# First expert product as 416 moving tokens and 128 stationary tokens, with small reorderings in mixer and cross attention

**Profiler page.** The page is one execution under the profiler, slowest core; times in us unless marked ns, Lnnn a source line. Parts: engine busy times, 40 slices in busy tenths (PEclk is TensorE's granted clock), DMA queues, the critical chain, the costliest instruction groups (busy, mean ns, idle before and its releaser), DMA issues.

```text
span 1965.7 us, 38363 instructions
## 1 busy us (share of the span) xinstructions
PE 1933.4 (98%) x13968; PEld 1899.0 (97%) x13968; DVE 1383.0 (70%) x2499; ACT 804.8 (41%) x1354; POOL 1080.6 (55%) x821
## 2 busy tenths in 40 slices
PE   8999998999999999999999999999999999999998
PEld 8999998998999999999999999999999999999997
DVE  6664666445598999999996911133358999999997
ACT  6544544334434533444444433343333333333332
POOL 1342344314334776677677677500078888888860
PEclk9999999999999999999999999999999999999998
DMA  7454423222463344344444444655579999999992
GB/s 270 143 175 155 155 92 105 76 86 67 140 194 125 110 136 133 131 131 131 137 134 136 134 131 131 233 179 185 172 260 365 387 385 388 390 386 387 384 395 104
DMA packets 186966, 391.30 MB, mean 199 GB/s; under 512 B 31600, under 2 KB 100880, under 8 KB 186768
## 3 DMA queue, kind: packets, MB, share of 16 engines
q1 hardware_dynamic: 146064, 306.22, 45.2%
q0 software_dynamic: 40832, 84.26, 11.7%
HBM read 322.25 MB, written 68.09 MB: 199 GB/s over the span
## 4 chain that ended last, share of the span: by engine, by line
PE 93%; DVE 3%; ACT 2%; DMA 1%; issue 1%; POOL 0%; DVEq 0%; ACTq 0%; SPq 0%
PE bank L1023 29%; PE bank L1025 29%; PE bank L1024 29%; PE bank L1435 1%; PE bank L1339 1%; PE bank L1367 1%; DMA wring<-in_w_x 1%; PE bank L1130 1%; PE bank L1099 1%; DVE h_lo L2528 0%; POOL h_lo L822 0%; DVE h_lo L2085 0%; DVE memn_lo L2149 0%; DVE sq_sum L2075 0%; DVE yT L2649 0%
## 5 line engine op out<-in xcount | busy, mean ns | idle before, releaser
L1023 PE MATMUL bank<-h_hi,u_hi 128*128 128x272 f32 x3056 | 888.2, 291 | 9.1 <-POOL h_lo L822 3.6
L1025 PE MATMUL bank<-h_hi,u_lo 128*128 128x272 f32 x3056 | 885.5, 290 | 0.0
L1024 PE MATMUL bank<-h_lo,u_hi 128*128 128x272 f32 x3056 | 880.2, 288 | 0.0
L1023 PEld LDWEIGHTS bank<-h_hi,u_hi 128*128 128x128 f32 x3056 | 576.7, 189 | 15.1 <-issue 7.9
L1024 PEld LDWEIGHTS bank<-h_lo,u_hi 128*128 128x128 f32 x3056 | 577.3, 189 | 0.4
L1025 PEld LDWEIGHTS bank<-h_hi,u_lo 128*128 128x128 f32 x3056 | 575.8, 188 | 0.0
L897 POOL DMA_INDIRECT scratch_gates<-total,gidx x384 | 442.7, 1153 | 169.3 <-issue 115.1
L1921 ACT ACTIVATE u_hi<-wring 128x1024 fp32r<-128x1024 f32 x271 | 286.7, 1058 | 346.6 <-PE bank L1025 299.2
L2428 DVE TENSOR_TENSOR u_lo<-wring,u_hi 128x1024 fp32r<-128x1024 f32 x252 | 307.3, 1221 | 153.0 <-ACT u_hi L1921 125.1
L813 POOL TENSOR_TENSOR u_lo<-wring,u_hi 128x1024 fp32r<-128x1024 f32 x65 | 162.9, 2510 | 333.2 <-ACT u_hi L1602 183.3
L1023 PE MATMUL bank<-w_hi,u_hi 128*128 128x384 f32 x1016 | 339.5, 334 | 0.0
(11 more groups left out here) (349 smaller groups left out, 2012.7 us busy)
## 6 DMA issues: line engine op xcount, KB each, us to landing
wring<-in_u SPq DMA_DIRECT2D x128, 512.0 KB
wring<-in_v SPq DMA_DIRECT2D x128, 512.0 KB
scratch_act<-actb SPq DMA_DIRECT2D x128, 272.0 KB, 2.1
scratch_gates<-zeros SPq DMA_DIRECT2D x64, 384.0 KB, 5.0
g<-scratch_gates SPq DMA_DIRECT2D x32, 768.0 KB, 4.8
a<-scratch_act SPq DMA_DIRECT2D x31, 768.0 KB
wring<-in_w_in SPq DMA_DIRECT2D x28, 512.0 KB, 3.7
wring<-in_w_x SPq DMA_DIRECT2D x24, 512.0 KB, 5.0
```

Of the source, the lines that this page charges most:

```text
L1023: pe.matmul(out, whi, xhi, start=first, stop=False)
L1024: pe.matmul(out, whi, xlo, start=False, stop=False)
L1025: return pe.matmul(out, wlo, xhi, start=False, stop=last)
```

**Old kernel.**

| quantity | value |
|---|---|
| median of 3 runs | 1965.84 us (1965.65 to 1967.37) |
| time of the profiled execution | 1967.53 us |
| span of its profile | 1965.7 us |
| TensorE busy | 1933.4 us (98%) |
| VectorE busy | 1383.0 us (70%) |
| GpSimd busy | 1080.6 us (55%) |
| ScalarE busy | 804.8 us (41%) |
| TensorE in the first expert product, 645 to 1418 us | busy 772.48 of 773.00 us, granted clock 1.00 |
| TensorE in the second expert product, 1418 to 1950 us | busy 532.00 of 532.00 us, granted clock 1.00 |

**Task.**

```python
x = x + mixed @ w_out
x = x + cross_attn(rmsnorm(x, g_cross), mk, mv, w_xq, w_xo)
x = x + peer(rmsnorm(x, g_ffn), w_pq, pk1, pk2, u_tab, v_tab)

def peer(...):                         # per block of tokens
    q = hb @ w_pq                      # 8 heads, two half keys each
    v1, i1 = top_k(s1, 16); v2, i2 = top_k(s2, 16)
    sc, pos = top_k(v1 + v2, 16)       # e: the experts chosen
    gate = softmax(sc)
    act = gelu(einsum('tpkd,td->tpk', u_tab[e], hb))
    return einsum('tpk,tpkd->td', gate * act, v_tab[e])
```

**Patch.** The 544 tokens are put in another order once, before the first expert product: 384 prompt tokens, the 32 sample tokens, then the last 128 prompt tokens. Each tile of experts is multiplied with the first 416 tokens moving, into one PSUM bank. After two tiles, the last 128 tokens are stationary and the two tiles of u move together, 256 columns. GELU, stores and the gather's addresses follow this layout, and the high halves of two tiles are made together. In the mixer, the last head's part of the output product goes chunk by chunk, one table load and one high half move, and VectorE instead of GpSimd makes one low half at the start. In cross attention the first head's queries are scaled in two halves. In the product keys one scatter step moves, and the pace at which VectorE puts low halves between its top-16 steps is 4.35 instead of 4.6.

```diff
+NF = ND + TS
+E_ALL = KEYS * KEYS
...
-LOW_EVERY = 4.6
-HALVES_AT = 16
+LOW_EVERY = 4.35
+HALVES_AT = 15
...
+        act_flat = d["act"].rearrange("g j p t -> (g j p t)")
+        act_cells = act_flat.rearrange("(n one) -> n one", one=1)
+        act_dense = act_flat[0:E_ALL * NF].rearrange("(g j p t) -> g j p t", j=GROUP, p=P, t=NF)
+        act_tokens = act_flat[E_ALL * NF:E_ALL * T].rearrange("(p g r k) -> g r p k", g=KEYS // GROUP, r=2, p=P)
...
+            def store_pair(g, k):
+
+                sp.wait_ge(pair_taken, g * 2 + (k + 1))
+                sp.dma_start(act_tokens[g, k], actp[:, k]).then_inc(pair_stored, 16)
+
+            def pairs_before(g, j):
+
+                if j == 0:
+                    store_pair(g - 1, 1)
+                elif j == 2:
+                    store_pair(g, 0)
...
-                sp.dma_start(d["act"][g, j], actb[:, j]).then_inc(act_stored[j], 16)
+                sp.dma_start(act_dense[g, j], actb[:, j]).then_inc(act_stored[j], 16)
+                if not pooled or j:
+                    pairs_before(g, j)
...
-            pool.wait_ge(lo_ready, 3)
+            pool.wait_ge(lo_ready, block_number(0, QR) + 1)
             pool.wait_ge(mlo_ready, 1)
-            pool.wait_ge(scaled, SCALED_FIRST)
-            of_head(0, QR)
             of_head(0, KR)
...
-                    pe.wait_ge(mixed_low, len(MIXED_EARLY))
-                    begin_output(N_WO, 0, 0, MIXED_EARLY, hs, MIXED_BANK)
+                    begin_by_chunk(MIXED_EARLY[:3])
...
-                    begin_output(N_WO, 0, 1, MIXED_EARLY, hs, MIXED_BANK)
+                    begin_by_chunk(MIXED_EARLY[3:])
...
-                    begin_output(N_WO, 1, 0, MIXED_EARLY[:4], hs, MIXED_BANK)
+                    begin_output(N_WO, 1, 0, MIXED_EARLY, hs, MIXED_BANK)
...
+            def begin_by_chunk(chunks):
+
+                halves_ready(N_WO)
+                for c in chunks:
+                    pe.wait_ge(mixed_low, MIXED_EARLY.index(c) + 1)
+                    for h in range(2):
+                        product(bank[MIXED_BANK[0, h]][:, 0:HT], 0, c, h, c == 0, False, hs)
...
+                    if first and t == 2:
+                        pe.wait_ge(xq_ready, 4)
...
-                pe.wait_ge(xq_ready, i * 2 + 2)
+                pe.wait_ge(xq_ready, 2 if first else i * 2 + 4)
...
-                if pooled and j == 0:
-                    pe.wait_ge(unit_taken, NPQ * 2 + 2)
-                    as_split(bank[2:4], 0, HALVES_FIRST, unit_done, hs)
-                else:
-                    for h in range(2):
-                        unit(g * GROUP + (NPQ + j), j, h, j)
+                pe.wait_ge(unit_taken, (g * GROUP + (NPQ + j)) * 2 + 2)
+                out = bank[2 + j % 2][:, 0:NF]
+                for c in range(C):
+                    if pooled and j == 0:
+                        pe.wait_ge(xl_ready, HALVES_FIRST + c + 1)
+                    m = passes(out, us[0][j][:, c], us[1][j][:, c], hs[0][:, c, 0:NF], hs[1][:, c, 0:NF],
+                               c == 0, c == C - 1)
+                m.then_inc(tile_done, 1)
+
+            def token_products(g, k, pooled):
+
+                if not pooled:
+                    pe.wait_ge(pair_taken, g * 2 + (k - 1))
+                hi, lo = (us01, us23)[k]
+                for c in range(C):
+                    m = passes(bank[k][:, 0:2 * P], hs[0][:, c, NF:T], hs[1][:, c, NF:T], hi[:, 0:2, c], lo[:, 0:2, c],
+                               c == 0, c == C - 1)
+                m.then_inc(unit_done, 4)
 
             for j in range(GROUP):
                 first_products(0, j, True)
                 if j == 0:
                     key_scores(1, 8 * PH, 4 * PH + 4, PH)
+                if j % 2:
+                    token_products(0, j // 2, True)
...
-                act.activation(table, eps[:, 0:1], ACT.Sqrt)
-
                 act.wait_ge(pv_taken, (i + 1) * NT + 2)
                 act.activation(sqo[:], od[:], ACT.Square).then_inc(dsq_ready, 1)
+                act.activation(table, eps[:, 0:1], ACT.Sqrt)
...
+                act.wait_ge(tile_done, g * GROUP + (j + 1))
+                act.wait_ge(act_stored[j], (g + 1) * 16)
+                act.activation(actb[:, j], bank[2 + j % 2][:, 0:NF], ACT.Gelu).then_inc(unit_taken, 2)
+
+            def pair_highs(g, k):
+
+                for j in (2 * k + 1, 2 * k + 2):
+                    next_high(g, j)
+
+            def pair_gelu(g, k):
+
+                act.wait_ge(unit_done, g * 8 + (4 + 2 * NPQ + 4 * k + 4))
+                act.wait_ge(pair_stored, g * 32 + (16 * k + 16))
+                act.activation(actp[:, k], bank[k][:, 0:2 * P], ACT.Gelu).then_inc(pair_taken, 1)
 
             def groups(g, n):
                 with act.Fori(0, n) as i:
-                    for j in range(GROUP):
-                        activations(i + g, j)
+                    for k in range(2):
+                        gelu(i + g, 2 * k)
+                        gelu(i + g, 2 * k + 1)
+                        pair_highs(i + g, k)
+                        pair_gelu(i + g, k)
...
             scale_values_half(2 + 5, 0)
+            scale_values_half(2 + 5, 1)
             dve.wait_ge(rms_ready, NORM_MEM + 1)
             step.link(dve.reciprocal(rmc[:], rmc[:]))
             for t in range(2):
                 diagonal(vr[:, t], P, rmc[:, t:t + 1])
-            scale_values_half(2 + 5, 1)
             for c in range(2, C):
                 low_of_memory(c)
+            dve.wait_ge(hi_ready, block_number(0, QR) + 1)
+            dve.tensor_tensor(us[1][HALF_SLOT[QR]], wring[:, S_QR], us[0][HALF_SLOT[QR]].bitcast(F32),
+                              ALU.subtract).then_inc(lo_ready, 1)
...
-            inverse_rms(NORM_CROSS)
+            dve.wait_ge(rms_ready, NORM_CROSS + 1)
+            for h in range(2):
+                step.link(dve.reciprocal(rms[:, half(h)], rms[:, half(h)]))
+                dve.wait_ge(x_taken, h + 3 + 2)
+                for b, raw in enumerate((qrT, krT)):
+                    dve.tensor_tensor(xqT[:, b, half(h)], raw[:, half(h)], rms[:, half(h)], ALU.mult).then_inc(xq_ready, 1)
...
-                dve.scalar_tensor_tensor(out=hx[c], in0=xT[:, c], scalar=gains[:, NORM_FFN, c:c + 1], in1=rms[:],
-                                         op0=ALU.mult, op1=ALU.mult).then_inc(hx_ready, 1)
+                for to, of in ((slice(0, ND), slice(0, ND)), (slice(ND, NF), slice(TP, T)), (slice(NF, T), slice(ND, TP))):
+                    a = dve.scalar_tensor_tensor(out=hx[c][:, to], in0=xT[:, c, of], scalar=gains[:, NORM_FFN, c:c + 1],
+                                                 in1=rms[:, of], op0=ALU.mult, op1=ALU.mult)
+                a.then_inc(hx_ready, 1)
```

More of the change, by code:

```diff
@@ L240, in encoder_step @@
         act_stored = [sem(f"act_stored{j}") for j in range(GROUP)]
+        tile_done, pair_taken = sem("tile_done"), sem("pair_taken")
+        pair_stored = sem("pair_stored")
         gate_ready = sem("gate_ready")
@@ L254, in encoder_step @@
         sf_ready, sq_pooled = sem("sf_ready"), sem("sq_pooled")
-        ys_ready, xs_added, sqs_ready, sums_s_ready, rms_s_ready = (
-            sem("ys_ready"), sem("xs_added"), sem("sqs_ready"), sem("sums_s_ready"), sem("rms_s_ready"))
+        xs_added, sqs_ready = sem("xs_added"), sem("sqs_ready")
         halves = Plan(nc, plan.end)
@@ L325, in encoder_step @@
         spare = Plan(nc, plan.start_of["wring"] + 4 * 4 * C * P)
-        actb = spare.place("actb", [P, GROUP, T])
+        actb = spare.place("actb", [P, GROUP, NF])
+        actp = spare.place("actp", [P, 2, 2 * P])
         fold = spare.place("fold", [P, NG])
@@ L357, in encoder_step @@
         tokf = ret.place("tokf", [P, NT])
+        row_at = ret.place("row_at", [P, 1])
         at = ret.place("at", [P, NT, TOPK])
@@ L478, in _ @@
         def _(sp):
-            for s in (*act_stored, kd_stored, mk_stored, mv_stored):
+            for s in (*act_stored, pair_stored, kd_stored, mk_stored, mv_stored):
                 sp.sem_inc(s, 16)
@@ L722, in first_group @@
                     first_tile(g, j, table, nxt, pooled)
-            with sp.Fori(0, U1_GROUPS) as i:
-                first_group(i, d["u"], i + 1, True)
+            first_group(0, d["u"], 1, True)
             with sp.Fori(0, W0 - 1 - U1_GROUPS) as i:
@@ L730, in load_acts @@
             def load_acts(g, p):
-                sp.dma_start(aring[p][:], d["act"][g].rearrange("j p t -> p j t")[:, :, 0:ND]).then_inc(ag_landed[p], 16)
+                sp.dma_start(aring[p][:], act_dense[g].rearrange("j p t -> p j t")[:, :, 0:ND]).then_inc(ag_landed[p], 16)
             def load_gates(g):
@@ L766, in _ @@
                             load_acts(g - 1, (g - 1 - W0) % 2)
+            store_pair(last, 1)
             def second_tiles(q, nxt):
@@ L904, in _ @@
                 low_block(FRONT + b, b % 4, b % 2)
-                if b >= NPQ - 2:
+                if b == NPQ - 1:
                     for n in range(cells, cells + EARLY):
```

(64 more changed lines are left out.)

**Effect.** The edit saved 0.89% of the run time.

The kernel took 1948.85 us (four runs, 1947.68 to 1949.49) against 1965.83 us: a ratio of 0.9911, 95% interval 0.9894 to 0.9928. Beside the experiments the kernel before took 1966.5 and 1966.6 us.

What follows compares the result with a forecast made beforehand. The prediction took TensorE to be the bound in the first expert product, where VectorE and ScalarE wait for it. It summed 1965.8 - 18 - 2 = 1945.8 us and predicted 1945.5 us, range 1940 to 1953.

Steps and rivals of the forecast that it cites:

- the sum: Whole kernel: 1965.8 - 18 - 2 = 1945.8 us, from the split's gain and the other moves' gain.
- The split saves 17 to 19 us: First expert product: a pair takes 11.81 us, 0.27 us less, so 64 pairs 17 us less; upper end 19 us.
- The upper end: First expert product: 24 fewer matmuls a pair, at some 12 ns each beside their columns, would save 19 us.
- No new wait: First expert product: stores, GELUs and weight halves of a pair have about 11.8 us and need under 4.
- rearranging the tokens: On VectorE: rearranging the tokens once, the larger part there, lies beside TensorE's work; no size given.
- The other moves are worth 2 us: TensorE's waits for the mixer's root (3.1 us) and first cross query (1.4 us): 2 us counted for the moves.
- A wait of 0.5 us in every pair: First expert product: two tiles' halves, released together after the token product, arrive late; 32 us in 64 pairs, time 1978 us.

**Why the sum came near and its terms did not.**

The main cause of the 17.0 us lies ahead of the expert product: waits of TensorE in mixer, cross attention and product keys, and the half clock behind one of them (TensorE's granted clock at 0.50, 1.2 instead of 2.4 GHz). With the reorderings alone, and the expert product as before, the kernel took 1951.1 us against 1966.5 us, 15.4 us less; with the split of the expert product alone it took 1967.5 us, no gain. In the trace of the reorderings alone the first cross scores start 13.2 us earlier, and behind them the waits of 2.6 us at the last product-key product and of 0.6 us in the first expert tile are gone. Both changes together give 17.0 us, so the split is worth some 2 us on top of the reorderings by the medians; by the traces it is 1.0 us from the first cross scores to the second expert product (1024.7 against 1025.7 us). Of the reorderings, two were tried singly, the order of the scatters and the waiting for the output product's chunks; what each of the others gives is only read from the waits that went.

- **"The split saves 17 to 19 us": the mis-sized term.** The prediction put a pair of tiles at 11.81 us. It measured 11.94 us, so 64 pairs save 8.7 us. The step that failed took 173.3 ns for 384 columns from the second expert product and drew a line from 125.8 ns for 272 columns, a point of the first product, through it to 186.9 ns for 416. In the first product 384 columns take 175.8 ns and 416 take 189.2 ns; 256 columns take 119.6 instead of 118.3 ns. Over 48 and 24 matmuls this is 0.14 us a pair, half of the expected gain of 0.27 us. The upper end went by the rate of 12 ns for each matmul saved, but what a matmul of 416 columns costs beside 416/2.4 ns is 15.9 ns, and one of 272 costs 12.5 ns. The Trainium skill (TensorE: Matmul & The Clock Gate, section "Back-to-back issue gap") gives N/2.4 + 2.5 ns for the isolated gap of a single matmul; by that, 416 columns would be an estimated 176 ns, and the 189.2 ns of the trace, with a weight load for every matmul, do not agree.
- **"No new wait": wrong.** VectorE's low half of u came late three times (3.7 us). Where the expert product begins TensorE waited 2.0 us, with 3.4 us of half clock behind it (at most 1.7 us lost). Less the 8.7 us and a wait of 0.5 us that went, this leaves about 2 us of gain: -8.7 + 3.7 + 2.0 + 1.7 - 0.5 = -1.8 us, where the medians show 1951.1 to 1948.9 us and the traces 1.0 us. With the reorderings absent the wait at the last product-key product was 7.5 us, since GpSimd's low half stood in its queue behind two scatters that waited 13.6 us for VectorE. Making that low half ahead of the two scatters, and nothing else, gave 7.1 us back (1967.5 to 1960.4 us). Nor did rearranging the tokens lie wholly beside TensorE's work, as the prediction had it: it took VectorE 9.8 instead of 7.7 us, 2.1 of the 5.3 us by which the two scatters then started later.
- **"The other moves are worth 2 us": the largest error.** The prediction counted two waits, 3.1 us for the mixer's root and 1.4 us for the first cross query, and took half of them. Both went entirely. It left out, from the same table, the 2.9 us for GpSimd's low halves in the last head, the 1.9 us for the memory's and the 2.6 us at the last product-key product, and it did not look at the granted clock. Up to the cross attention the waits fell from 15.7 to 6.9 us, and two stretches of half clock, 10.2 us long, went. Where the output product was again made to wait for all six chunks at once, a wait of 3.0 us and 3.4 us of half clock came back, and the kernel took 5.4 us more than the changed one.
- **"A wait of 0.5 us in every pair" as the way to slower:** low halves did come late, but in three pairs only (0.9, 1.0 and 1.8 us), and at the longest not for the late release. There the high half had been ready since 1062.5 us, and VectorE, which had sat idle until 1064.5 us, began the low half only at 1077.4 us, behind its other steps in the order of its program. Whether the new pace of 4.35 made these three late was not run.
- **The sum.** 18 + 2 us was forecast and 17.0 us measured, of which the reorderings alone give 15.4 us. The two terms were wrong by about as much in opposite directions, so it is luck that the time came out near, and it says little for the argument.

Left open is the early stretch of 3.4 us at half clock. It stands at 39.9 us in the kernel before, at 24.7 us in a kernel with the same mixer and at 25.2 us in the kernel with the reorderings alone, whose mixer is that of the kernel after; in the kernel after it is absent. So its 1.7 us can't be put down to the change.

**What to carry to other kernels.**

Price a matmul from a stream of the same product, near the number of columns that it will have: some 2.5 ns in 173 took away nearly half of the expected gain here, and which difference between the two products makes them is open. Read the whole table of waits in every stage that a diff touches, and beside each wait the granted clock behind it, since a wait of 3 us here cost nearly 5. When a faster or changed stage needs a half made by a busy engine, look at what stands ahead of it in that engine's queue.

**What the hardware showed.**

- **Half clock behind a short wait.** Behind or late in waits of TensorE of 1.9 to 3.0 us, and late in one of 7.5 us, the granted clock fell to 0.50 for 3.4 or 6.8 us though matmuls ran on. In two runs it fell for 3.4 us behind a wait of 0.8 or 0.9 us that ten matmuls of one column followed. At half clock 416 columns took 347 ns from start to start, which is 416/1.2 ns, against 189 ns. It did not follow every time: the wait of 2.6 us at 629 us in the kernel before had none behind it. The Trainium skill (TensorE: Matmul & The Clock Gate, section "What's actually happening") says that a gate passes half or all of the clock by how busy TensorE has been; the two levels agree with the 347 ns and 0.50 of this trace.
- **The cost of a matmul beside its columns was not constant** within the first expert product: 12.5 ns at 272 columns, 13.3 at 320, about 15.8 at 384, 15.2 at 400 and 15.9 at 416.
- **The profile's releaser can be the wrong one of several.** In the kernel after it gave the 2.0 us wait to ScalarE's high half; with GpSimd's low half made earlier, TensorE began the tile without that wait.
